# Causal pooling layer: two buffers for the split differences, and the product scaled by ScalarE, gated by VectorE

### What does this kernel compute?

```python
def multiscale_pool(u_ext, pos, w_group, scale):
    b, n, c = u_ext.shape
    t = n - POOL_HIST
    s = jnp.cumsum(u_ext.astype(jnp.float32), axis=1)
    ...
    for g, w in enumerate(POOL_WINDOWS):
        ...
        outs.append((end[..., sl] - start) / cnt)
    pooled = jnp.concatenate(outs, axis=-1)
    d = (pooled - u_ext[:, POOL_HIST:].astype(jnp.float32)).astype(u_ext.dtype)
    y = jnp.einsum('btgc,gcd->btgd', d.reshape(b, t, POOL_GROUPS, POOL_GC), w_group)
    return y.reshape(b, t, c) * scale

def gated_out(mix, xo, gate, w):
    return (jnp.concatenate([mix, xo], axis=-1) * jax.nn.silu(gate)) @ w
```

### What was edited?

`d_hi` and `d_lo` get a second buffer, so a unit's split waits for the product of the unit before the last. ScalarE, after `d_hi` of the next unit, reads the two banks and writes them, multiplied by the channels' scales, into `mix` in SBUF (a pass for each bank; `ys_read` counts them and frees the bank). VectorE multiplies the whole unit by the gates in place, in one instruction.

```diff
-    d_hi, d_lo = (c.sb(n, [P, CT, CN], F32R) for n in ("d_hi", "d_lo"))
+    d_hi, d_lo = (c.sb(n, [P, 2, CT, CN], F32R) for n in ("d_hi", "d_lo"))
...
                 for dt in range(CT):
                     if n:
-                        pe.wait_ge(mx_d, CT * (n - 1) + dt + 1)
+                        pe.wait_ge(ys_read, CT * (n - 1) + dt + 1)
                     for ct in range(CT):
...
-                        nc.tensor.matmul(Y_BANKS[dt][:, :], wh, d_hi[:, ct, :], start=(ct == 0), stop=False)
...
+                        nc.tensor.matmul(Y_BANKS[dt][:, :], wh, d_hi[:, n % 2, ct, :], start=(ct == 0), stop=False)
...
                 act.wait_ge(d_d, n + 1 + fixed[n + 1])
-                if n:
-                    act.wait_ge(y_d, CT * n)
-                nc.scalar.copy(d_hi[:, :, :], dd[:, :, :]).then_inc(dh_d, 1)
+                if n >= 2:
+                    act.wait_ge(y_d, CT * (n - 1))
+                nc.scalar.copy(d_hi[:, n % 2, :, :], dd[:, :, :]).then_inc(dh_d, 1)
+            n = unit(i, 1)
+            if n is not None:
+                g, ch = units[n]
+                if n == 0:
+                    act.wait_ge(s_in, 16)
+                if n >= 2:
+                    act.wait_ge(m_out[n % 2], 16 * (n // 2))
+                for dt in range(CT):
+                    act.wait_ge(y_d, CT * n + dt + 1)
+                    nc.scalar.activation(mix[:, n % 2, dt, :], Y_BANKS[dt][:, :], ACT.Copy,
+                                         scale=sc_col[:, CT * g + dt:CT * g + dt + 1]).then_inc(ys_read, 1)
             yield
...
                 dve.wait_ge(dh_d, n + 1)
-                if n:
-                    dve.wait_ge(y_d, CT * n)
-                nc.vector.tensor_tensor(d_lo[:, :, :], dd[:, :, :], d_hi[:, :, :].bitcast(F32), ALU.subtract).then_inc(dl_d, 1)
+                if n >= 2:
+                    dve.wait_ge(y_d, CT * (n - 1))
+                nc.vector.tensor_tensor(d_lo[:, n % 2, :, :], dd[:, :, :], d_hi[:, n % 2, :, :].bitcast(F32), ALU.subtract).then_inc(dl_d, 1)
...
             n = unit(i, 1)
             if n is not None:
-                g, ch = units[n]
                 dve.wait_ge(g_in[n % 2], 16 * (n // 2 + 1))
-                if n >= 2:
-                    dve.wait_ge(m_out[n % 2], 16 * (n // 2))
-                for dt in range(CT):
-                    dve.wait_ge(y_d, CT * n + dt + 1)
-                    nc.vector.scalar_tensor_tensor(mix[:, n % 2, dt, :], Y_BANKS[dt][:, :], sc_col[:, CT * g + dt:CT * g + dt + 1],
-                                                   gate[:, n % 2, dt, :], ALU.mult, ALU.mult).then_inc(mx_d, 1)
+                dve.wait_ge(ys_read, CT * (n + 1))
+                nc.vector.tensor_tensor(mix[:, n % 2, :, :], mix[:, n % 2, :, :], gate[:, n % 2, :, :], ALU.mult).then_inc(mx_d, 1)
             yield
```

More of the change, by code:

```diff
@@ L2192, in pool_mixing @@
     sum_v, sum_p = c.sem("sums_dve"), c.sem("sums_pool")
-    d_d, dh_d, dl_d, y_d, mx_d, out_d = (c.sem(n) for n in ("d_ready", "d_hi_done", "d_lo_done", "y_done", "mix_ready", "stored"))
+    d_d, dh_d, dl_d, y_d, ys_read, mx_d, out_d = (c.sem(n) for n in (
+        "d_ready", "d_hi_done", "d_lo_done", "y_done", "y_scaled", "mix_ready", "stored"))
     units = [(g, 2 * half + k) for half in range(2) for g in range(G) for k in range(2)]
@@ L2231, in sp @@
                 if n >= 2:
-                    sp.wait_ge(mx_d, CT * (n - 1))
+                    sp.wait_ge(mx_d, n - 1)
                 if ch >= 2:
@@ L2247, in sp @@
                 g, ch = units[n]
-                sp.wait_ge(mx_d, CT * (n + 1))
+                sp.wait_ge(mx_d, n + 1)
                 sp.dma_start(bT[g * CT * P:(g + 1) * CT * P, CN * ch:CN * (ch + 1)].rearrange("(c p) n -> p c n", p=P),
@@ L2321, in pe @@
                     if n:
-                        pe.wait_ge(mx_d, CT * (n - 1) + dt + 1)
+                        pe.wait_ge(ys_read, CT * (n - 1) + dt + 1)
                     for ct in range(CT):
                         wh, wl = wg_hi[:, g, ct, dt * P:(dt + 1) * P], wg_lo[:, g, ct, dt * P:(dt + 1) * P]
-                        nc.tensor.matmul(Y_BANKS[dt][:, :], wh, d_hi[:, ct, :], start=(ct == 0), stop=False)
-                        nc.tensor.matmul(Y_BANKS[dt][:, :], wh, d_lo[:, ct, :], start=False, stop=False)
-                        last = nc.tensor.matmul(Y_BANKS[dt][:, :], wl, d_hi[:, ct, :], start=False, stop=(ct == CT - 1))
+                        nc.tensor.matmul(Y_BANKS[dt][:, :], wh, d_hi[:, n % 2, ct, :], start=(ct == 0), stop=False)
+                        nc.tensor.matmul(Y_BANKS[dt][:, :], wh, d_lo[:, n % 2, ct, :], start=False, stop=False)
+                        last = nc.tensor.matmul(Y_BANKS[dt][:, :], wl, d_hi[:, n % 2, ct, :], start=False, stop=(ct == CT - 1))
                     last.then_inc(y_d, 1)
```

### What does the profiler show before the change?

One profiled execution on the slowest core, in us unless ns is written; L12 is line 12 of the kernel. 1 busy time (PEld: TensorE's weight loads), 2 busy tenths in 40 slices (PEclk: granted clock), 3 DMA queues, 4 the chain that ended last, 5 costly groups with the idle time before them and its releaser, 6 DMA issues. The chain is left out here.

```text
span 3392.0 us, 50784 instructions
## 1 busy us (share of the span) xinstructions
PE 3237.9 (95%) x19441; PEld 2772.9 (82%) x19441; DVE 1371.1 (40%) x2711; ACT 1099.9 (32%) x2154; POOL 414.9 (12%) x576
## 2 busy tenths in 40 slices
PE   7999999899999999989999999997999999996999
PEld 7999999777777777878888887886999888785887
DVE  4331223233222215556667663323222246655332
ACT  4112232122222224455566663112223254112211
POOL 3310000101111112222222210000000012221000
PEclk9999999999999999989999999998999999987999
DMA  5444533579889974432233325333333544756431
GB/s 160 132 130 134 162 112 118 157 216 296 292 280 320 301 225 136 123 125 87 86 90 94 94 65 172 109 99 99 113 107 101 164 131 151 224 167 204 135 109 55
DMA packets 409344, 514.92 MB, mean 152 GB/s; under 512 B 50791, under 2 KB 298088, under 8 KB 407679
## 3 DMA queue, kind: packets, MB, share of 16 engines
q1 hardware_dynamic: 386263, 443.96, 42.2%
q0 software_dynamic: 22848, 67.78, 6.3%
HBM read 387.78 MB, written 124.22 MB: 151 GB/s over the span
## 5 line engine op out<-in xcount | busy, mean ns | idle before, releaser
L385 ACT ACTIVATE z_st_p<-bank 128x352 f32<-128x352 f32 (+3 forms) x325 | 168.4, 518 | 654.8 <-PE bank L360 654.5
L360 PE MATMUL bank<-h00hi,w_hi_p 128*128 128x352 f32 x984 | 324.9, 330 | 4.6 <-DVE h00lo L1114 3.2
L360 PE MATMUL bank<-h00hi,w_lo_p 128*128 128x352 f32 x984 | 316.9, 322 | 0.0
L360 PE MATMUL bank<-h00lo,w_hi_p 128*128 128x352 f32 x984 | 316.7, 322 | 0.0
L1684 PE MATMUL bank<-w_hi_o,b_hi_o 128*128 128x512 f32 x748 | 292.1, 390 | 13.7 <-DVE w_lo_o L1616 13.7
L1686 PE MATMUL bank<-w_lo_o,b_hi_o 128*128 128x512 f32 x748 | 292.1, 390 | 0.0
L1685 PE MATMUL bank<-w_hi_o,b_lo_o 128*128 128x512 f32 x748 | 292.0, 390 | 0.0
L360 PE MATMUL bank<-h01hi,w_hi_p 128*128 128x512 f32 x656 | 274.2, 418 | 0.0
L786 PE MATMUL bank<-pT_fa,v_fa 128*128 128x256 f32 x1092 | 271.3, 369 | 1.9 <-issue 1.2
L360 PE MATMUL bank<-h01hi,w_lo_p 128*128 128x512 f32 x656 | 258.3, 394 | 0.0
L360 PE MATMUL bank<-h01lo,w_hi_p 128*128 128x512 f32 x656 | 257.2, 392 | 0.0
(11 more groups left out here) (308 smaller groups left out, 6625.9 us busy)
## 6 DMA issues: line engine op xcount, KB each, us to landing
k_raw_sf<-in_cache_fox_k SPq DMA_DIRECT2D x128, 512.0 KB, 5.6
v_raw_sf<-in_cache_fox_v POOLq DMA_DIRECT2D x128, 512.0 KB, 5.8
z<-z_st_p SPq DMA_DIRECT2D x112, 512.0 KB, 2.8
w_raw_p<-in_fox_w_in SPq DMA_DIRECT2D x80, 512.0 KB, 5.2
b_raw_o<-bT SPq DMA_DIRECT2D x32, 768.0 KB, 6.3
w_raw_p<-in_pool_w_in SPq DMA_DIRECT2D x48, 512.0 KB, 5.0
out<-tok_p SPq DMA_DIRECT2D x64, 256.0 KB, 4.2
w_raw_o<-z SPq DMA_DIRECT2D x62, 256.0 KB, 2.8
```

Of the source, the lines that this page charges most:

```text
L360: last = nc.tensor.matmul(bank[:, 0:width], wt[:, u, k, :], h[:, k, at0:at0 + width], start=(m == 0), stop=(m == MM - 1))
L385: nc.scalar.activation(z_st[0:rows_t, t % 2, at0:at0 + width], bank[0:rows_t, 0:width], tiles[t][2]).then_inc(z_read, 1)
```

### What were the times without the change?

| | before |
|---|---|
| median of 3 runs | 3387.96 us (3386.34 to 3390.99) |
| the profiled execution, its span | 3393.66 us, 3392.0 us |
| granted TensorE clock, mean | 0.981 |
| TensorE busy (PE) | 3237.9 us, 95% |
| VectorE busy (DVE) | 1371.1 us, 40% |
| ScalarE busy (ACT) | 1099.9 us, 32% |
| GpSimd busy (POOL) | 414.9 us, 12% |

### What did the forecast say?

TensorE was taken to bound this stretch, with seven waits of 23.2 us in all for the mixed product. Projection -2.7 us and tail -2.4 us sum to -5.1 us, slightly more with the clock: 3382.5 us, range 3377 to 3388.

### What happened to the run time?

About level: a run takes 0.22% more time than it did.

The change made the kernel slower: 3397.95 us against 3389.89 us before (medians of 13 runs each), a ratio of 1.0022 with a 95% interval of 1.0015 to 1.0029.

The account below looks back on a forecast made before the run.

Parts of the forecast that it names:

- 2.7 us among the projection's matmuls: Layer 1's projection: 2 us less by the time of the 6.1 us wait, plus 0.7 us: -2.7 us.
- 2.4 us in the tail behind them: Tail: 3.6 us gained up to the last product, 1.2 us lost at the end behind it: about -2.4 us.
- the change gives only 1.40 - 1.22, about 0.2 us a unit: Tail, where VectorE sets the pace: VectorE's mix falls from 1.40 to 1.22 us, about 0.2 us a unit.
- 2 us less: Among the projections, VectorE nearly full: estimated 2 us less by the time of TensorE's 6.1 us wait.
- Its first wait: Tail's first unit: TensorE's 3.20 us wait goes, as ScalarE frees the bank; VectorE passes on about 1.7 us.
- the longer end: Behind the last product: 0.75 us become 0.59 us on ScalarE and 1.22 us on VectorE with a hand-over, 1.2 us more.
- The way to the other side: Projection: 32 added ScalarE passes delay evictions and the longer end is not made up, 3396 us; slower had chance 0.08.

Follow-up runs that it names:

- the split alone: Changed kernel with one buffer for d_hi and d_lo again; ScalarE still scales out of the banks, VectorE multiplies in SBUF: 3397.72 us, ratio 1.0023.

### Why was the prediction wrong?

The forecast was 3382.5 us, a gain of about 5 us: 2.7 us among the projection's matmuls and 2.4 us in the tail behind them. Measured were 3397.95 us, 8 us more than before. Below, the first stretch runs from the first unit's `d_lo` to the end of the twelfth unit's product, and the tail from there to the output projection's first split of mixed rows, each read from one trace of a kernel.

**The main cause.** VectorE's multiplication by the gates got both operands from SBUF, and in that form it takes turns with GpSimd, which adds the other half of the window sums: 1.99 to 2.06 us in the 8 of 16 units that met these adds, 1.22 to 1.34 us in the others, where the old mix out of PSUM took 1.40 us beside them. Where VectorE is full the fifth unit came 8.97 us after the fourth and no longer 8.11 us, and the next two distances grew by as much (7.69 to 8.54 us, 13.14 to 14.02 us). With the scaled product left in PSUM, so that one operand comes from SBUF, and both ScalarE's passes and the second buffers kept, the fifth unit comes after 8.11 us again and the kernel takes 3385.92 us, 0.9990 of before (0.9981 to 0.9999).

**The step that failed** is "the change gives only 1.40 - 1.22, about 0.2 us a unit": the forecast let a unit's mix fall from 1.40 us to 1.22 us, and it rose to 1.99 us. The 1.22 us were read from `d_lo`, an instruction of the same size with both operands in SBUF, and put in as a fixed cost. It looked like one because `d_lo` starts just ahead of GpSimd's next add, and there it was GpSimd that paid: its two adds took 3.10 us beside `d_lo` in the kernel before, and 2.19 us where VectorE stood idle. The instruction behind `d_lo` meets that add and waits in its turn. So the sign of the term was wrong: of the 0.86 us that the fifth unit lost, the mix has 1.99 - 1.40 = 0.59 us, and the rest is VectorE's next sum, which now meets GpSimd's adds longer, and a mix that starts 0.09 us later after `d_lo`. From the second to the seventh `d_lo` VectorE needed 47.79 us and not 43.88 us (2922.30 to 2970.09, before 2924.27 to 2968.15), and that ate the 1.3 us that the second buffer had won in the second unit and put TensorE's longest wait at 6.9 us instead of 6.1 us. Where 2 us less were forecast by the end of that wait, that end came 1.8 us later (53.29 us after the first `d_lo`, before 51.47 us).

The whole first stretch took 143.93 us, before 137.97 us. Of these 5.96 us TensorE stood idle for 3.8 us: 2.0 us up to the end of its longest wait and 1.9 us before an eviction. Another 2.0 us it lost to a lower granted clock, an estimate from its busy time and the granted clock in slices of 1 us; 1.7 us of them came right behind the eviction. So the eviction has a good half of this stretch in this trace. By itself it does not carry the loss, as other kernels with the same wait show below.

The trace before held the sign of the failed term. While GpSimd summed, VectorE's split of the projection's weights, which also subtracts two tiles in SBUF, took 2.19 us, and 1.22 us elsewhere; and one `d_lo` of the tail, which came when GpSimd had begun, took 1.80 us. From the timeline of the kernel before, GpSimd's two adds with VectorE idle, then VectorE's rows:

```profile
3037.35 2.19 POOL L2281 TENSOR_TENSOR acc_pm<-acc_pm 128x524 f32<-128x524 f32 x2
...
2958.87 2.19 DVE L319 TENSOR_TENSOR w_lo_p<-w_raw_p,w_hi_p 128x1024 fp32r<-128x1024 f32 x1
...
3065.51 1.80 DVE L2418 TENSOR_TENSOR d_lo_pm<-dd_pm,d_hi_pm 128x1024 fp32r<-128x1024 f32 x1 [1.86 <-ACT d_hi_pm L2346]
```

The Trainium skill's page SBUF — State Buffer, section Who interferes with whom, states the rule: a VectorE instruction with two SBUF inputs contends with a GpSimd instruction that reads SBUF, and one with a single SBUF input (outside VectorE's two-port modes) does not. These traces agree: beside GpSimd's adds 1.99 us with two SBUF inputs, 1.28 us for the two halves with one, and GpSimd's own two adds at 3.97 us and 3.10 us.

**The tail** was forecast at -2.4 us and gave +0.49 us. Its first wait, 3.20 us, did go, and VectorE reached the sums of the fifteenth unit 9.63 us after the twelfth product, not 11.87 us: 2.2 us won. But at that time GpSimd was still summing, since its sums start when a transfer has landed, and that came hardly earlier (7.04 us after that product, before 7.35 us). So the multiplication took 1.99 us and the four sums 1.56 + 3.84 us, before 1.58 + 2.16 us. Of the lead 0.59 us were left at the fifteenth `d_lo` (17.43 us after the product, before 18.02 us); the next multiplication, 1.99 us again, and the longer end took these, and the last mixed product was ready 36.48 us after the twelfth product, before 35.66 us. Where the scaled product stayed in PSUM, the tail was 43.25 us against 45.66 us. That these -2.4 us are the number forecast is no proof of its terms, since it is one trace of another kernel, whose first stretch gained only 0.8 us of the 2.7 us forecast.

**What of the forecast held.** The second buffers do bring a gain, though the forecast gave it no number by itself: alone they make the kernel 0.9985 of before (0.9976 to 0.9994), 135.31 us in the first stretch against 137.97 us and 41.47 us in the tail against 45.66 us. The longer end was sized rightly: from TensorE's last product to the last mixed row it took 2.02 us, before 0.75 us, 1.27 us more where 1.2 us were forecast. Beside the split nothing of the buffers' gain is seen (3397.95 us with both, 3397.72 us with the split alone). In the first stretch the trace shows the second unit's `d_lo` 4.22 us behind the first one's with both and 5.53 us with the split alone, but with both the first multiplication meets GpSimd and takes 2.06 us, and with the split alone 1.23 us. Why the rest does not show was not tried.

**The way to the other side** that the prediction named, ScalarE's passes delaying evictions, 3396 us, came near the measured time with the wrong reason. The passes do cost a wait: ScalarE stood before `d_hi` for VectorE, then scaled twice, and only then evicted, and TensorE's next matmul waited for that. ScalarE's rows, then TensorE's, of the changed kernel:

```profile
2984.53 1.05 ACT L2347 CAST d_hi_pm<-dd_pm 128x1024 fp32r<-128x1024 f32 x1 [12.82 <-DVE dd_pm L2421]
2985.48 1.26 ACT L2357 ACTIVATE mix_pm<-bank,sc_col_pm 128x512 f32<-128x512 f32 x2
2986.63 1.08 ACT L385 ACTIVATE z_st_p<-bank 128x512 f32<-128x512 f32 x2
...
2987.28 0.50 PE L360 MATMUL bank<-h11hi,w_hi_p 128*128 128x512 f32 x1 [1.86 <-ACT z_st_p L385]
```

But 32 such passes added to the kernel before, with its mix untouched, made a wait of 1.7 us at the same place and no measurable difference, 1.0001 of before (0.9992 to 1.0010). And with the scaled product in PSUM the eviction still came late, a wait of 2.1 us, in a kernel no slower than before. In neither trace did the granted clock fall behind that wait, as it did in the changed kernel's; with the split alone it did not fall either (a wait of 2.3 us), and that kernel's median is as slow, 3397.72 us. Why it fell in the one trace stays open.

### What carries over to other kernels?

Moving work from PSUM to SBUF changes not only an instruction's own cost but whom it meets: before a VectorE operation gets a second SBUF operand, look in the timeline at what GpSimd does beside it, and price it by the longest rows of such operations there, not by the median. A saving that brings an engine forward can be lost if the engine then arrives in the middle of what it had missed before. When a change has two parts, forecast and run each by itself: here one alone gave 0.15% and the other took 0.23%.

### What did the runs show of the hardware beyond that?

The pairing costs both sides: GpSimd's two adds went from 3.10 to 3.97 us (2.19 us with VectorE idle), VectorE's multiplication took 1.99 us instead of the 1.23 us that it took with GpSimd idle, and over the whole kernel the two engines' busy time rose by 10 us each.

A short wait of TensorE did not always cost its clock. Ahead of the changed kernel's 1.86 us wait the granted clock was 1.00 (2980 to 2985 us); behind it, from 2988.4 to 2990.9 us, it was 0.50, the lower level of 1.2 GHz, and from 2991.5 us on 1.00 again, 2.4 GHz. With ScalarE's passes added to the kernel before, a wait of 1.69 us at the same place was followed by 1.00 (2980.7 to 2984 us), and so was one of 2.31 us with the split alone (2984 to 2987 us).

ScalarE's copy of 128x512 out of a bank took 0.68 us with a scale for each partition, where the evictions of the same size without one took 0.60 us; the forecast had priced it at 0.59 us. The two write different tiles, and how much of the difference the scale makes was not tried.
